# A two-layer diffusion trunk on eight cores: a new start, mLSTM's pieces reordered and shared with GpSimd, and Hyena's pieces dealt to every fourth unit of local attention

### What is the reference?

```python
def trunk_layer(x, mod, p, mixer):
    h = rmsnorm(x, p['g_ff1']) * (1 + part(1)) + part(0)
    x = x + 0.5 * part(2) * swiglu(h, p['w1_gate'], p['w1_up'], p['w1_down'])
    h = rmsnorm(x, p['g_mix']) * (1 + part(4)) + part(3)
    y, ctx_state = mixer(h)          # mLSTM | global attention | local attention | Hyena
    x = x + part(5) * y
    h = rmsnorm(x, p['g_ff2']) * (1 + part(7)) + part(6)
    x = x + 0.5 * part(8) * swiglu(h, p['w2_gate'], p['w2_up'], p['w2_down'])

def hyena_filter(L, p):
    ...
    z = jnp.sin(fr * (feats @ p['filt_w1'] + p['filt_b1']))
    z = jnp.sin(fr * (z @ p['filt_w2'] + p['filt_b2']))
    filt = z @ p['filt_w3'] + p['filt_b3']
    return filt * jnp.exp(-dist[:, None] * deltas[None, :])

# one step of mLSTM, in both directions over the tokens
    num = einsum(s, vc) + w_inter[..., None] * einsum(qc, C)
    hc = num / jnp.maximum(jnp.abs(den), jnp.exp(-mt))[..., None]
    C_new = decay[..., None, None] * C + einsum(wk, kc, vc)
# and then
    hs = h_f + rev(h_b)
    hs = hs * lax.rsqrt(jnp.mean(hs * hs, -1, keepdims=True) + EPS)
    y = hs * p['g_mlstm'] * jax.nn.sigmoid(o)
```

### What was edited?

At the start, the filter's bias is added by VectorE instead of by a matmul, the squares of the first norm come between the filter's tiles, and the first SwiGLU runs its first twelve column blocks on half 0 before half 1. TensorE waits for h slice by slice. Two more modulation pieces move into the mixer of layer 0.

In mLSTM, GpSimd multiplies the state by its decay, adds the second direction and multiplies by the gate; VectorE's four or eight narrow operations become one or two wide ones. The copy of the state for TensorE ("cb") and the inverse root ("mr") are steps of their own. The preparation of the second half is interleaved with the gates; the stabiliser ("mm", "scl") and the scaling of the queries ("qs") go into the dealt list, `fill`, of which two pieces instead of one follow every third unit. Local attention's preparation no longer waits for all of mLSTM. Hyena's pieces are dealt to every fourth unit instead of every second.

```diff
     def mods_at(self, l, s, g):
-        if (l, s) == (0, 0) and g >= 3:
-            return ((0, 1 + g),)
+        if (l, s) == (0, 0) and g >= 5:
+            return ((0, g - 1),)
...
     def mix_mods(self, l):
-        return [(0, i) for i in range(12, 18)] if l == 0 else []
+        return [(0, i) for i in range(10, 18)] if l == 0 else []
...
-    def pe_h(self, l, s, c):
-        self.PE.wait_ge(*self.upto("act_h", (l * 3 + s) * 16 + c * 8 + 7))
+    def pe_h(self, l, s, c, k):
+        self.PE.wait_ge(*self.upto("act_h", (l * 3 + s) * 16 + c * 8 + k))
...
-    UNITS = tuple((j, c) for c in range(2) for j in range(6)) + tuple((j, c) for j in range(6, NFF) for c in range(2))
+    def ff_units(self, l, s):
+        n = 12 if (l, s) == (0, 0) else 6
+        return [(j, c) for c in range(2) for j in range(n)] + [(j, c) for j in range(n, NFF) for c in range(2)]
...
-            if (l, s, n) == (0, 0, 4):
+            if (l, s, n) == (0, 0, 8):
                 self.pe_tail((0, 0))
...
-            if n == 0 or c == 1:
-                self.pe_h(l, s, c)
             for k in range(8):
+                self.pe_h(l, s, c, k)
                 i = PE.mm(pg[:], w[:, k, jj * 128:(jj + 1) * 128], self.hT[:, k, CH(c)], k == 0, k == 7)
...
-        first = 4 if tag == (0, 0) else 0
+        first = 9 if tag == (0, 0) else 0
...
+        gates = [("gt", 1, 0), ("q", 0, 1), ("gl", 0, 0), ("q", 1, 1), ("k", 0, 1), ("k", 1, 1), ("kv", 4, 0), ("cum", 0, 0), ("kv", 5, 0), ("kv", 6, 0), ("kv", 7, 0)]
+        gates += [("gx", 0, 0)] + [("og", t, 0) for t in (4, 5, 6, 7)]
+        second = prep(0, 1)
+        for i, x in enumerate(gates):
+            out.append(x)
+            if i and i % 3 and second:
+                out.append(second.pop(0))
+        out += second
+        qs = [[("qs", x, c)] for c in (0, 1) for x in ((0, 1) if c == 0 else (2, 3))]
+        late_qs = [[("qs", x, c)] for c in (1, 0) for x in ((0, 1) if c else (2, 3))]
         jobs = self.mix_mods(l)
+        fill = [[("w", 0, 0)], [("w", 1, 0)]] + qs
         for i in range(8):
-            ml += [("u", 0, i), ("u", 1, i), ("n", 0, i), ("n", 1, i)]
+            fill += [[("u", 0, i)], [("u", 1, i)]]
+            if i >= 5:
+                fill.append([("mr", i - 1, 0)])
+            fill += [[("n", 0, i), ("cb", 0, i)], [("n", 1, i), ("cb", 1, i)]]
+            if i == 0:
+                fill += [[("mm", 0, 0)]]
+            if i in (1, 2):
+                fill += late_qs[i * 2 - 2:i * 2]
+            if i >= 5:
+                fill.append([("my", i - 1, 0)])
             if i < 7:
-                ml += [("w", 0, i + 1), ("w", 1, i + 1)]
+                fill += [[("w", 0, i + 1)], [("w", 1, i + 1)]]
...
             if i >= 5:
-                ml.append(("mt", i - 1, 0))
-        ml.append(("mt", 7, 0))
-        late = prep(1, 0) + prep(1, 1)
+                fill.append([("mt", i - 1, 0)])
+        fill += [[("mr", 7, 0)], [("my", 7, 0)], [("mt", 7, 0)]]
+        fill += [[x] for x in prep(1, 0) + prep(1, 1)]
...
-            if ml:
-                out.append(ml.pop(0))
-            elif late:
-                out.append(late.pop(0))
-            elif n >= 80 and n % 2 and hy:
+            if fill:
+                for xs in fill[0:2 if n % 3 == 2 else 1]:
+                    out += xs
+                fill = fill[2 if n % 3 == 2 else 1:]
+            elif n >= 80 and n % 4 == 1 and hy:
                 out.append(hy.pop(0))
...
             elif kind == "u":          # VectorE
-                for j in range(2):
-                    for g in range(2):
-                        rows = slice(g * 64, g * 64 + 64)
-                        y = DVE.stt(Clo[rows, x, j, :], Clo[rows, x, j, :], m["dec"][rows, t, x * 2 + j:x * 2 + j + 1],
-                                    pb[rows, j * 130 + g * 65:j * 130 + g * 65 + 65], ALU.mult, ALU.add)
+                for g in range(2):
+                    rows = slice(g * 64, g * 64 + 64)
+                    y = DVE.tt(Clo[rows, x, :, :], Clo[rows, x, :, :], pb[rows, 0:260].rearrange("p (a b) -> p a b", a=2)[:, :, g * 65:g * 65 + 65], ALU.add)
...
-                    for hh in range(4):
-                        y = DVE.stt(hv[:, hh, :], nv[:, hh, 0:64], rd[:, hh:hh + 1], hv[:, hh, :], ALU.mult, ALU.add)
-                    y.then_inc(*self.done("dve_hn", (l, x, i)))
+                    DVE.tt(R4(m["sq1"][:, x, :]), nv[:, :, 0:64], rb, ALU.mult).then_inc(*self.done("dve_hn", (l, x, i)))
...
-                    for hh in range(4):
-                        hc = slice(hh * 64, hh * 64 + 64)
-                        y = DVE.stt(m["sgo"][:, t, hc], m["hf"][:, t, hc], m["ssn"][:, q, hh:hh + 1], m["sgo"][:, t, hc], ALU.mult, ALU.mult)
-                y.then_inc(*self.done("dve_ya", (l, x)))
+                    hv = R4(m["hf"][:, t, :])
+                    y = DVE.tt(hv, hv, m["ssn"][:, q, :].unsqueeze(2).to_broadcast([128, 4, 64]), ALU.mult)
+                y.then_inc(*self.done("dve_hm", (l, x)))
...
                 if n == 6:
-                    self.after(POOL, *self.ml_end(l))
+                    self.after(POOL, ("pe_n", (l, 0, 7)), ("pe_n", (l, 1, 7)))
...
+                POOL.tt(self.Clo[:, x, :, :], self.Clo[:, x, :, :], m["dec"][:, t, x * 2:x * 2 + 2].unsqueeze(2).to_broadcast([128, 2, 65]), ALU.mult
+                        ).then_inc(*self.done("pool_dec", (l, x, i)))
...
+                POOL.tt(hv, hv, m["sq1"][:, x, :], ALU.add).then_inc(*self.done("pool_add", (l, i, x)))
+                POOL.wait_ge(*self.upto("pool_add", (l, i, x)))
+                POOL.tt(m["sq1"][:, x, :], hv, hv, ALU.mult).then_inc(*self.done("pool_sq", (l, i, x)))
+            elif kind == "my":
+                POOL.wait_ge(*self.upto("dve_hm", (l, x)))
+                for t in (x, 7 - x):
+                    POOL.wait_ge(*self.upto("pool_go", (l, t)))
+                    y = POOL.tt(m["sgo"][:, t, :], m["hf"][:, t, :], m["sgo"][:, t, :], ALU.mult)
+                y.then_inc(*self.done("pool_ya", (l, x)))
...
         for t in range(8):             # pe_filters
+            if t == 4:
+                for k in range(8):
+                    self.pe_sq((0, 0), k, 0)
-            pb = B["f3", t] = self.bank(("dve_f3", t))
+            pb = B["f3", t] = self.bank(("dve_f3a", t))
             PE.wait_ge(*self.upto("act_sin", (1, t // 4)))
-            PE.mm(pb[:], f["z2"][:, TK(t)], f["fw3"][:, :], True, False)
-            PE.mm(pb[:], self.ones_f[0:1, :], f["fb3"][0:1, :], False, True).then_inc(*self.done("pe_f3", t))
+            PE.mm(pb[:], f["z2"][:, TK(t)], f["fw3"][:, :], True, True).then_inc(*self.done("pe_f3", t))
...
         for t in range(8):             # dve_filters
+            tmp = f["fb"][:, t % 2, :]
             DVE.wait_ge(*self.upto("pe_f3", t))
+            DVE.tt(tmp, B["f3", t][:], f["fb3"], ALU.add).then_inc(*self.done("dve_f3a", t))
...
     def pe_program(self):
         self.pe_filters()
-        for k in range(8):
-            self.pe_sq((0, 0), k, 0)
...
-        m["pack1"] = np.concatenate([fvec, fw2, fw3, k["hwin"]], axis=1)
-        m["pack2"] = np.concatenate([k["featsT"], fw1, fb3], axis=1)
+        m["pack1"] = np.concatenate([fvec, fw2, fw3, k["hwin"], fb3], axis=1)
+        m["pack2"] = np.concatenate([k["featsT"], fw1], axis=1)
```

More of the change, by code:

```diff
@@ L28 @@
 CHAIN = {}
-for chain, steps in (("dve_gate", "lf cum c0 CT wkm wkl r P2 r2 P dec bm tw mf0 mf1 mf2 mf3 mf4 mf rhs2 scl"), ("dve_filt", "w1 w2 w3 w4 f3 fs0 fs"),
[2 rows of a table removed]
+for chain, steps in (("dve_gate", "lf cum c0 CT wkm wkl r P2 r2 P dec bm tw mf0 mf1 mf2 mf3 mf4 mf rhs2 scl"), ("dve_filt", "w1 w2 w3 w4 f3a f3 fs0 fs"),
[2 rows of a table added]
                      ("act_ml", "aq ak ktok sgo"), ("pe_mlp", "pq pk kv og gt cum X bm tw scl"), ("pe_hy", "hu ht F G"), ("pe_at", "pre qss rot v"), ("pe_fil", "f f3")):
@@ L285, in declare @@
         self.ost = self.hT[:].rearrange("p a b -> p (a b)").bitcast(F32).rearrange("p (a b) -> p a b", a=8)
-        self.aoff = 16384
+        self.aoff = 12288
         f = {}
-        for nm, shp, dt in (("z1", [128, T], F32), ("z2", [128, T], F32), ("rr", [128, T], F32), ("ii", [128, T], I32), ("pack2", [128, 1664], F32),
-                            ("pack1", [128, 908], F32), ("fs", [128, 4], F32)):
+        for nm, shp, dt in (("z1", [128, T], F32), ("z2", [128, T], F32), ("rr", [128, T], F32), ("ii", [128, T], I32), ("pack2", [128, 1152], F32),
+                            ("pack1", [128, 1420], F32), ("fs", [128, 4], F32), ("fb", [128, 2, 512], F32)):
             f[nm] = self.carve(shp, dt)
@@ L596, in pe_ffn @@
     def pe_ffn(self, l, s):
-        PE = self.PE
-        for n, (j, c) in enumerate(self.UNITS):
+        PE, units = self.PE, self.ff_units(l, s)
+        for n, (j, c) in enumerate(units):
             g, jj = j // 2, j % 2
-            if (l, s, n) == (0, 0, 4):
+            if (l, s, n) == (0, 0, 8):
                 self.pe_tail((0, 0))
@@ L628, in act_ffn @@
```

(69 more changed lines are left out.)

41 lines of the change are left out of this document (20 added, 21 removed), and 4 rows, old and new, of the table CHAIN.

### Where does the old version spend its time?

One profiled execution on the slowest core, in us unless ns is written; L12 is line 12 of the kernel. 1 busy time (PEld: TensorE's weight loads), 2 busy tenths in 40 slices (PEclk: granted clock), 3 DMA queues, 4 the chain that ended last, 5 costly groups with the idle time before them and its releaser, 6 DMA issues.

```text
span 1705.2 us, 26619 instructions; the slowest of 8 cores (1702.6 to 1705.2 us)
## 1 busy us (share of the span) xinstructions
PE 1538.4 (90%) x9496; PEld 763.5 (45%) x9496; DVE 618.6 (36%) x1338; ACT 588.6 (35%) x1077; POOL 181.8 (11%) x281
## 2 busy tenths in 40 slices
PE   5899999997767899999999999999667789999996
PEld 1334444454544444444444444446444444444443
DVE  2222211447765544121123221135675454411113
ACT  2241111656653425111133111165665442511114
POOL 1000000222131000000000000031212101000000
PEclk9999999997889999999999999999797999999998
DMA  9988824706525478984098764430301547852022
GB/s 186 188 142 122 125 42 63 128 1 133 101 40 102 75 124 146 172 145 86 17 165 140 122 120 78 70 79 1 91 8 28 100 75 126 146 98 38 0 52 99
DMA packets 31500, 160.87 MB, mean 94 GB/s; under 512 B 3947, under 2 KB 7659, under 8 KB 17548
## 3 DMA queue, kind: packets, MB, share of 16 engines
q0 software_dynamic: 23664, 141.71, 49.5%
q1 hardware_dynamic: 7708, 17.46, 3.2%
HBM read 289.29 MB, written 9.45 MB: 175 GB/s over the span
## 4 chain that ended last, share of the span: by engine, by line
PE 80%; DVE 8%; issue 5%; ACT 5%; DMA 1%; DVEq 0%; POOL 0%; ACTq 0%; SPq 0%; POOLq 0%
PE ps L71 79%; DVE sb_arena L90 2%; DVE sb_Clo L90 2%; ACT sb_arena L77 2%; DVE sb_arena L80 2%; ACT sb_hT L77 1%; DMA sb_arena<-pack 1%; ACT sb_rstd L77 1%; DVE sb_arena L93 1%; ACT sb_sqb L77 1%; PE ps L74 0%; ACT L77 0%; DVE sb_f32s L80 0%; DVE sb_arena L96 0%; DVEq L68 0%
## 5 line engine op out<-in xcount | busy, mean ns | idle before, releaser
L71 PE MATMUL ps<-sb_hT,sb_slot 128*128 128x512 bf16 x2432 | 546.1, 383 | 14.9 <-ACT sb_hT L77 14.1
L77 ACT ACTIVATE sb_arena<-ps 128x512 bf16<-128x512 f32 (+6 forms) x556 | 287.2, 546 | 585.6 <-PE ps L71 583.4
L71 PE MATMUL ps<-sb_arena 128*128 128x512 bf16 (+5 forms) x2424 | 402.2, 312 | 60.5 <-ACT sb_arena L77 36.4
L71 PEld LDWEIGHTS ps<-sb_hT,sb_slot 128*128 128x128 bf16 x2432 | 235.9, 99 | 299.4 <-issue 33.1
L71 PEld LDWEIGHTS ps<-sb_arena 128*128 128x128 bf16 (+1 forms) x2424 | 199.5, 104 | 255.3 <-issue 105.0
L80 DVE TENSOR_TENSOR sb_arena<-sb_arena,ps 128x512 bf16<-128x512 f32 (+1 forms) x208 | 125.9, 605 | 476.8 <-PE ps L71 471.4
L71 PE MATMUL ps<-sb_hT,sb_arena 128*128 128x512 bf16 x1088 | 237.1, 379 | 0.0
L77 ACT ACTIVATE sb_sqb<-sb_xT 128x512 bf16<-128x512 f32 x112 | 68.9, 626 | 327.0 <-DVE sb_xT L90 303.2
L90 DVE SCALAR_TENSOR_TENSOR sb_xT<-ps,sb_Gcoef,sb_xT 128x512 f32<-128x512 f32 x96 | 72.1, 751 | 277.6 <-PE ps L71 277.6
L71 PEld LDWEIGHTS ps<-sb_hT,sb_arena 128*128 128x128 bf16 x1088 | 105.6, 98 | 126.1 <-issue 0.3
L71 PE MATMUL ps<-sb_arena,sb_slot 128*128 128x512 bf16 x608 | 138.6, 379 | 3.8 <-DVE sb_arena L80 3.8
(11 more groups left out here) (109 smaller groups left out, 915.3 us busy)
## 6 DMA issues: line engine op xcount, KB each, us to landing
sb_slot<-w_gu POOLq DMA_DIRECT2D x27, 1024.0 KB, 16.8
sb_slot<-w_ada POOLq DMA_DIRECT2D x25, 1024.0 KB, 11.2
sb_arena<-w_gu POOLq DMA_DIRECT2D x17, 1024.0 KB, 19.2
sb_arena<-w_down POOLq DMA_DIRECT2D x24, 704.0 KB, 7.6
sb_arena<-w_ada POOLq DMA_DIRECT2D x11, 1024.0 KB, 13.3
sb_slot<-w_in POOLq DMA_DIRECT2D x10, 1024.0 KB, 16.2
sb_slot<-dftF POOLq DMA_DIRECT2D x6, 1024.0 KB, 17.7
sb_slot<-dftG POOLq DMA_DIRECT2D x8, 768.0 KB, 7.9
```

Source lines behind the costliest of these rows:

```text
L71: return BLANK if self.e is None else self.e.matmul(out, lhsT=lhsT, rhs=rhs, start=start, stop=stop)
L77: return BLANK if self.e is None else self.e.activation(out=out, in_=in_, func=func, bias=bias, scale=scale)
```

### How fast was the old version?

| | |
|---|---|
| time, median of 3 runs | 1714.16 us (1714.06 to 1714.98) |
| time of the profiled execution | 1706.25 us, its slowest core's span 1705.2 us |
| busy: TensorE, VectorE, ScalarE, GpSimd | 1538.4, 618.6, 588.6, 181.8 us |
| chain that ended last | TensorE 80%, VectorE 8%, issue 5%, ScalarE 5% |
| DMA queues | 160.87 MB moved, mean 94 GB/s |

### What was predicted before the run?

TensorE, busy 90% of the span, was taken as the bound, with time won only where it idles, is clocked lower or does removable work: 1714 - 15 (start) - 3 (later stage starts) - 22 (mixers) = 1674 us, range 1656 to 1694.

### What happened to the run time?

The kernel now needs 1.6% less time.

The changed kernel takes 1686.54 us against 1714.57 us for the kernel before in the same rounds, a ratio of 0.9835 (95% interval 0.9813 to 0.9858): 28 us less. On the profiled execution the slowest core's span fell from 1705.2 to 1685.3 us, and the median core's from 1703.9 to 1679.2 us. The cores, which lay within 2.6 us of each other before, now lie 15.6 us apart.

A forecast was written before the change was run, and what follows sets the result against it.

The forecast's parts named there:

- The forecast's own terms for the start: Start: 16 us from bias products, 3 us from waiting per slice, minus about 2 us for the pack; net about 15 us.
- its other side: Mixers and local attention: longer GpSimd links and undealt Hyena pieces lose 30 us and more per two layers; 1722 us, slower 0.03.
- The mixers: Mixers of both layers: VectorE work to GpSimd and reordering save 11 us per layer, some 22 of about 50 idle us.
- dealing Hyena's pieces to every fourth unit is neutral: Local attention and Hyena: the wider spacing costs nothing, as six dense transforms move behind attention.
- The bias products' own 8 x 2.0 = 16 us: Start, filter's third product: moving the bias off TensorE takes eight matmuls of 2.0 us, 16 us, from the chain.
- the hiding of VectorE's 0.7 us additions: Start, filter: VectorE's bias addition of about 0.7 us a tile is hidden behind the 2.0 us product.
- The wait per slice: First product about 5 us earlier, of which 3 remain; another 3 us saved at later stage starts.
- the larger pack: Start: the first pack grows and makes it about 2 us later.
- VectorE's small operations set the pace of mLSTM: mLSTM: VectorE is busy 15 to 16 of 20 us; its small operations, and waits for them, set the pace.
- 16.0 us of waiting for transposes' input in layer 1: Layer 1, under the mixers: TensorE waits 16.0 us for transposes' input, besides 15.3 us for ScalarE.

### Why was the prediction right in its direction and range, and wrong in its terms?

The forecast was 1674 us, faster, in a range of 1656 to 1694; measured are 1686.5 us. The terms were off by more than the sum, and partly cancelled: gains larger than forecast met a loss that was not forecast at all, and that the time fell into the range is luck. The forecast's own terms for the start add up to 17 us (16 + 3 - 2) and not to 15, and the 1722 us of its other side do not follow from its terms: with the gains at the start kept, 1714 - 18 + 30 gives 1726.

**The main cause.** The gain is what two larger gains leave after a loss. On the median cores of the profiled executions the shorter start gives 22.5 us up to the end of the first gate and up products. The mixers give 28 us up to the end of global attention. Hyena's spacing takes 25 us back. That makes 25.4 us, of 24.7 us between these cores' spans; the 28 us are the difference of the kernels' times. With the spacing put back alone (every second unit), the kernel took 1662.9 us, and the stretch from global attention to Hyena's last product fell from 105.6 and 103.8 us to 89.9 and 94.9 us. The new spacing alone, put into the kernel before, lengthened that stretch by 26.8 us.

**The step that failed: "dealing Hyena's pieces to every fourth unit is neutral".** I counted TensorE's work, which is indeed the same, and took the six dense transforms that move behind attention as the whole matter. They are the small part: with only these six kept behind attention and the other ten pieces at every second unit, the kernel took 1662.1 us, and 19.4 us were back of the 24.6 that all sixteen at every second unit bring. What costs is the spread of the ten pieces, whose convolutions and products run on VectorE and ScalarE. At such a piece ScalarE waited up to 3.7 us for VectorE with the exps of attention behind it, and as long with every second unit. But there a projection of 3.6 us is close and TensorE works through the wait; with every fourth it has none in reach and stood for 3.4 and 4.7 us at the two pieces that multiply in layer 1. In layer 0's stretch TensorE was not busy for 24.1 instead of 15.2 us, and at a clock of 0.89 instead of 0.94 the same products kept it busy 4.9 us longer. The forecast's way to the other side did name undealt Hyena pieces that leave local attention waiting for ScalarE; in layer 1 these waits did grow behind global attention, from 6.0 to 13.7 us, and I gave them too little weight.

The Trainium skill, "TensorE: Matmul & The Clock Gate", section "Architectural detail: the array is 16× 32×32, not 1× 128×128", says that ScalarE and VectorE take their instructions strictly in order. The trace agrees: at the first of the two pieces TensorE had ended all its products, the scores among them, at 1322.2 us, and the exps started at 1324.9 us, as the copy ended.

**The start was mis-sized: 15 us forecast, 24.4 measured at the first feed-forward product, 22.5 at the end of the first feed-forward.** The bias products' own 8 x 2.0 = 16 us were right, and so was the hiding of VectorE's 0.7 us additions. Missed was what the products beside them do: 2.0 us each before, 1.5 and then 0.92 us each without the single-row products between them, 6.4 us in all. With the bias back on TensorE but the squares still between the tiles, the first feed-forward product came at 63.5 instead of 48.4 us, and 9.8 us of the gain were gone at the end of the stage. The wait per slice brought the first product forward by 4.9 us on core 7, the larger pack cost 0.9 us and not 2, and the squares between the tiles made TensorE wait 1.7 us for ScalarE. On core 7 these add up to 24.7 us of the measured 24.6.

The granted clock, as the profile gives it, was of no help: it reads 1.00 in 28 to 34 us of both kernels, where the products' own pace shows half speed. On core 7 its first record is a stretch at full speed, from 78.3 us in the kernel before and from 32.2 us in the changed one; ahead of it there is none.

**The wait per slice of h was taken for 3 us at the start and 3 us later; it brings nothing that was measured.** The forecast had TensorE start on the first slice of h instead of waiting for all eight. With one wait for all eight slices again the ratio to the kernel before was 0.9814 (0.9798 to 0.9830), against 0.9835 (0.9813 to 0.9858) with a wait per slice. The first product then starts 4.5 us later and the first feed-forward is 7.7 us shorter. Where the lead goes can be followed. The first 32 products, fed by ScalarE at one slice in 0.7 us, end 2.1 us earlier for a start 5.0 us earlier; the clock's records show half speed there in both kernels (45.9 to 56.1 us, and 47.1 to 57.3 us with one wait for all, core 7), and the earlier products run into more of it. The next weights are not there sooner, so the rest of the lead is spent waiting for them: 3.2 to 4.1 us on four cores, against 1.3 to 2.1 us with one wait for all. And behind that longer wait these four cores run at half speed for 3.4 to 6.8 us; in the four profiled kernels with this start and the wait per slice the first feed-forward takes 168.2 to 171.9 us on cores where that happens and 164.2 to 167.6 us on the others. With one wait for all no core's clock falls there. A clock of 13/16 (see below) on six cores of the changed kernel adds an estimated 1.3 to 2.8 us to that stage (3/16 of its 6.7 to 15.1 us). At the later stages the 3 us do not show either: from the mixers' first products to the first scores the kernel with one wait for all is 1.4 and 3.2 us shorter; why was not followed.

**The mixers: 22 us forecast, 28 measured.** The reading that VectorE's small operations set the pace of mLSTM was right, and its size too. With the state's decay, the sum of the directions and the gate back on VectorE and the new order kept, VectorE worked 15.2 and 14.7 us more, the two stretches of global attention became 17.0 and 14.2 us longer, and the kernel took 1709.7 us. The new order alone lengthens them by 7.9 and 5.3 us, against 4.8 and 6.4 us won ahead of the first score in that kernel: by itself it is worth about nothing. It moved work into a stretch that, as I read it, could hold it only once VectorE was relieved; the relief without the new order was not run. One reading was wrong: I took 16.0 us of waiting for transposes' input in layer 1 for mLSTM's. Only 7.2 were; the other 8.7 stand in local attention. mLSTM's did not shrink but became 11.2 us of waiting for GpSimd. What shrank in that stretch were the waits for ScalarE, from 9.2 to 1.6 us.

### What carries over to other kernels?

Pieces dealt into a latency-bound loop are not fillers of equal worth: set those that end in a slow chain on another engine close to dense ones, so that the matrix engine has several microseconds of work at hand at each wait, and test the spacing alone. Count instructions as well as elements on VectorE: here a plain addition of twice the width (287 ns) cost what a multiply-and-add of the old width had (281 ns), and in a stretch that waits on VectorE each microsecond taken off it was worth about one. Split a total of waits by stage before booking it to one: more than half of the transposes' 16.0 us belonged elsewhere. An earlier start is worth what is left of it at the end of the stage; follow it to there, since it may only lengthen the wait for the next weights, and the clock may fall behind that wait.

### What did the runs show of the hardware that was not expected?

- fp32 products that alternate with products of a single contraction row stayed at 2.0 us each for 32 us without a gap in the kernel before. In the changed kernel with the bias back on TensorE, which has eight bf16 products in their middle, both kinds ran at 1.0 to 1.1 us behind these (full clock from 47.7 us), and seven products later at 2.0 again (half clock from 54.6 us).
- In the changed kernel's profiled execution the granted clock was below full for stretches in the middle of dense products, which the kernel before does not show. Windows on core 7, second feed-forward of layer 0:

```profile
640.00:660.00 20.00, 20.00 (x104) 8.90 (x103) 3.72 (x6) 2.99 (x5) 0.53 (x1) 0.89 1.02 158
660.00:680.00 20.00, 20.00 (x136) 9.62 (x133) 4.15 (x8) 2.99 (x5) 2.11 (x4) 1.00 1.03 173
```

  The records put it at 13/16 of full speed, for 15 to 49 us in all on each core. At 3/16 of that time it costs up to 9 us (an estimate) and can be part of why the cores lie 15.6 us apart. The 1686.5 us may hold some of it: the other two runs that the ratio uses show mean clocks of 0.952 to 0.965, those of the kernel with one wait for all slices 0.961 to 0.971. Of the other kernels' profiled executions only the one with the bias on TensorE shows it, on two cores. The Trainium skill, "TensorE: Matmul & The Clock Gate", Part 1, tells of a peak-current limit at 13/16 that acts on a whole die once three of its cores run dense matmuls, and holds while the load lasts. The measurement here differs, and it decides: the clock of 13/16 came and went by pairs of cores, each pair at times of its own, and what called it was not tried.
